# A new order and new layouts for the mixer of an encoder block on eight cores

## The edit

- "oth" projects only the four k heads of dilation 16 (128 matmuls of 512 columns) and the v of those heads. Instead of the other 1024 tokens of dilations 1 and 4 it normalises the 256 nearest neighbour tokens once (OXH) and stores them; the mixer reads them back (XH) and projects k (kh), v and the pool's edge (uh) from them.
- v is projected token-major: the tokens are the stationary operand, the weights of two heads the moving one with 256 columns. ScalarE evicts with a scale per token. No transposes are left. Norm factors per token come from 8 and 24 one-column matmuls of the squares.
- The rotary swap on TensorE and ScalarE's copy are gone: VectorE reads the projection's bank, with two 64-partition products that read the opposite half.
- The mixer begins with the pool channels and v, and attention steps are woven between halves of q and k projections. Dilation 16 has 8 query tiles of 128 in place of 2 of 8x64.
- The gains and squares of the own tokens are taken within "oth"; the memory input moves from the start of "oth" to the start of ffn 1 (own); the angle tables are made in small steps through ffn 1 (other), in a region of their own, and parked in DRAM. The weight queue's wait for them is gone.
- At the end, the first half's final norm runs beside the last down projections.

```diff
+    work = [('k', h, hf) for h in range(4) for hf in range(2)]
+    work += [('v', pr, u) for pr in range(2) for u in range(8)]
+    prep = [('prep', c, hf) for hf in range(2) for c in range(KC)]
+    for n, unit in enumerate(work):
+        yield unit
+        if n == 3:
+            yield ('halo',)
+        if n >= 4:
+            yield from prep[(n - 4) * 32 // 20:(n - 3) * 32 // 20]
...
+    for t in range(10):
+        if t < 8:
+            steps.append(('score', j, g, t))
+        if g == 0 and j and t < 2:
+            steps += [('merge', j - 1, 2 * t), ('merge', j - 1, 2 * t + 1)]
+        if t >= 2:
+            steps.append(('value', j, g, t - 2))
...
+def weave(bulk, held):
+
+    n = len(bulk)
+    for i, unit in enumerate(bulk):
+        yield unit
+        yield from held[i * len(held) // n:(i + 1) * len(held) // n]
...
+    yield from u(3)
+    yield from u(2)
+    yield from v(0, 0)[:6]
+    yield ('pw', 3)
+    yield from v(0, 0)[6:]
+    yield from u(1)
+    yield from v(1, 0)[:5]
...
+            bulk = []
+            if (j, g) == (1, 2):
+                bulk += v(0, 1)
+            if (j, g) == (2, 0):
+                bulk += v(1, 1)
+            if (j, g) == (2, 1):
+                bulk += v(2, 1)
+            bulk += [(kind, j, g, hf, part) for kind in 'qk' for hf in range(2) for part in range(2)]
+            if g < 2:
+                bulk.append(('kh', j, g))
+            yield from weave(bulk, held)
             held = att_steps(j, g)
-    yield from held
+    yield from weave([('wop', i) for i in range(3)], held)
+    for i in range(4):
+        yield ('merge', 3, i)
+        yield ('wop', 3 + i)
+    yield ('wop', 7)
+    for i in range(8):
+        yield ('wof', i)
+    for i in range(8, 32):
...
+            if i == 5:
+                yield ('mstat', 0, 0)
+            if i >= 6:
+                yield from MEMORY[(i - 6) * 64 // 82:(i - 5) * 64 // 82]
...
+    XN = {'f1o': XA, 'mixo': XA, 'f1w': XB, 'mixw': XB, 'crs': XB, 'f2': XB}
...
+        def project_v(key, ring, wts, tokens):
+
+            ps = next_bank(key, ring)
+            for k in range(KC):
+                flat = wts[k // 8][:].rearrange("p k c -> p (k c)")
+                ins = nc.tensor.matmul(ps[:, 0:256], tokens(k), flat[:, k % 8 * 256:(k % 8 + 1) * 256],
+                                       start=k == 0, stop=k == KC - 1)
             ins.then_inc(pe_done.h, pe_done.up(key))
...
-            elif st[0] == 'swap':
-                hd, hf = st[1:]
-                i = rope_index['ko', hd, hf] % 2
-                pe.wait_ge(act_done, act_done.at(('oqf', hd, hf)))
-                ps = next_bank(('oswap', hd, hf), 'M')
-                nc.tensor.matmul(ps[:], SWP[:], OQF[i][:], start=True, stop=True).then_inc(
...
+                kind, pr, u = st
+                if u == 0:
+                    wv = [weights(), weights()]
+                project_v(('ov', pr, u), 'F', wv, lambda k: tile_ap(XA[:, k, :], 2, u))
...
+            elif st[0] == 'uh':
+                g = st[1]
+                pe.wait_ge(xh_in, 16)
+                ps = next_bank(st, 'F')
+                for side, at in ((0, slice(248, 256)), (1, slice(0, 8))):
+                    for k in range(KC):
+                        ins = nc.tensor.matmul(ps[:, side * 8:side * 8 + 8], wt[:, k, :], XH[:, k, at],
+                                               start=k == 0, stop=k == KC - 1)
...
+            elif st[0] == 'kh':
+                project(st, 'A', wt, KC, lambda k: XH[:, k, :], 256)
+                used()
...
+                for n, kt in enumerate(kts):
+                    nc.tensor.matmul(ps[:, 0:128], VG[g][:, kt, cols], p[:, n * 128:(n + 1) * 128],
+                                     start=n == 0, stop=n == len(kts) - 1)
+                for n in range(len(kts)):
+                    ins = nc.tensor.matmul(ps[:, 128:256], ONB[:], p[:, n * 128:(n + 1) * 128],
+                                           start=n == 0, stop=n == len(kts) - 1)
...
+                nc.scalar.activation(out=OV[:, pr, u, :], in_=PS[bank_of[key]][:, 0:256], func=AF.Copy,
+                                     scale=RSTO[:, u:u + 1]).then_inc(act_done.h, act_done.up(key))
...
+        def memory_input():
+
+            for c in range(KC):
+                dve.wait_ge(mem_in[c // 2 % 4], 16 * (c // 8 + 1))
+                col = gain_col['mem'] * KC + c
+                V.tensor_scalar(out=MN[:, c, :], in0=MF[c // 2 % 4][:, c % 2, :], scalar1=GN[:, col:col + 1],
+                                scalar2=None, op0=ALU.mult).then_inc(dve_done.h, dve_done.up(('mn', c)))
+                if c:
+                    dve.wait_ge(act_done, act_done.at(('sqm', c)))
+                    own()
+                    V.tensor_tensor(out=ACM[:], in0=SQM[c % 2][:], in1=ACM[:], op=ALU.add).then_inc(
+                        dve_done.h, dve_done.up(('acm', c)))
...
+            if p == 1:
+                memory_input()
...
+                    if last and after == 'fin' and n == 20:
+                        inverse('fin', 0)
+                        own()
+                    if last and after == 'fin' and n > 20:
+                        for c in range((n - 21) * 16 // 11, (n - 20) * 16 // 11):
+                            final(c, 0)
...
-        def rotate(q, ps, cos, sin, t1, t2, out, key):
+        def rotate(key, ps, turned, cos, sin, t1, out, done, w):
+
+            dve.wait_ge(pe_done, pe_done.at(key))
             own()
-            V.tensor_tensor(out=t1[:], in0=q, in1=cos, op=ALU.mult).then_inc(dve_done.h, dve_done.up('t1'))
-            V.tensor_tensor(out=t2[:], in0=ps, in1=sin, op=ALU.mult).then_inc(dve_done.h, dve_done.up('t2'))
+            V.tensor_tensor(out=t1[:, 0:w], in0=ps[:, 0:w], in1=cos, op=ALU.mult).then_inc(dve_done.h, dve_done.up('t1'))
+            for low, high in ((0, 64), (64, 0)):
+                V.tensor_tensor(out=turned[low:low + 64, 0:w], in0=ps[high:high + 64, 0:w], in1=sin[low:low + 64],
+                                op=ALU.mult).then_inc(dve_done.h, dve_done.up('t2'))
+            emptied[key] = ('dve', dve_done.n)
             own()
-            V.tensor_tensor(out=out, in0=t1[:], in1=t2[:], op=ALU.add).then_inc(dve_done.h, dve_done.up(key))
+            V.tensor_tensor(out=out, in0=t1[:, 0:w], in1=turned[:, 0:w], op=ALU.add).then_inc(
+                dve_done.h, dve_done.up(done))
 
...
+            elif st[0] == 'halo':
+                rs = RS['mixo'][:, 0:256]
+                for c in range(KC):
+                    V.tensor_tensor(out=OXH[:, c, :], in0=XA[:, c, 0:256], in1=rs, op=ALU.mult).then_inc(
+                        dve_done.h, dve_done.up('oxh'))
+            elif st[0] == 'prep':
                 c, hf = st[1:]
+                dve.wait_ge(tab_out, 64)
+                dve.wait_ge(x_in[c][hf], 32)
+                gained('f1w', c, hf)
                 add_square('f1w', hf * KC + c, c, hf)
...
-                        if gi == 0 and p == 0:
-                            pool.wait_ge(dve_done, dve_done.at(('angle', 'w')))
-                        elif gi == 0:
```

More of the change, by code:

```diff
@@ L86, in oth_order @@
 def oth_order():
[L88 to L108, removed]
@@ new lines, in att_steps, with value_tiles, v, u @@
+    return steps
+def value_tiles(g):
+    return 10 if g < 2 else 8
+def weave(bulk, held):
[3 more added lines that the diff above has]
+        yield from held[i * len(held) // n:(i + 1) * len(held) // n]
+def mixer_order():
+    def v(g, pr):
+        return [('v', g, pr, t) for t in range(value_tiles(g))]
+    def u(g):
+        return [('u', g, 0), ('u', g, 1), ('uh', g)]
+    yield from u(3)
[5 more added lines that the diff above has]
+    yield from v(1, 0)[:5]
+    yield ('pw', 2)
+    yield from v(1, 0)[5:]
+    yield from u(0)
+    yield from v(2, 0)[:4]
+    yield ('pw', 1)
+    yield from v(2, 0)[4:]
+    yield ('pw', 0)
@@ L252, in program @@
     WD = [sb("wd%d" % i, [128, G, 128], BF16) for i in range(NWD)]
[L254 to L264, removed]
+    c_end = top[0]
+    top[0] = sg_at
+    SQG = [sb("sqg%d" % i, [128, 512], F32) for i in range(3)]
+    top[0] = b_at
     POSI = sb("posi", [128, 512], I32)
@@ new lines, in program @@
+    assert top[0] <= b_at + 32768
+    top[0] = c_at
+    COS = sb("cos1", [128, NT], F32)
+    SIN = sb("sin1", [128, NT], F32)
+    OV = sb("ov", [128, 2, 8, 256], BF16)
+    KST = [sb("kst%d" % i, [128, NT], BF16) for i in range(2)]
+    OT1 = sb("t1o", [128, 512], F32)
+    assert top[0] <= sg_at
+    top[0] = wd_at
+    OXH = sb("oxh", [128, KC, 256], BF16)
+    OSW = [sb("swo%d" % i, [128, 512], F32) for i in range(2)]
+    assert top[0] <= c_end
+    top[0] = a_at
+    ST = [sb("st%d" % i, [128, 4, 256], BF16) for i in range(2)]
@@ L289, in program @@
[L289 to L297, removed]
+    assert top[0] <= b_at
+    top[0] = a_at
+    VG = [sb("vg%d" % g, [128, (10, 10, 16)[g], 256], BF16) for g in range(3)]
+    XH = sb("xh", [128, KC, 256], BF16)
@@ L298, in program @@
```

(199 more changed lines are left out.)

943 lines of the change are left out of this document (427 added, 516 removed).

## What the kernel has to compute

```python
h = x + 0.5 * swiglu(rmsnorm(x), w_gate, w_up, w_down)          # ffn 1
z = rmsnorm(h) @ w_in        # pool channels 512 | q 1536 | k 1536 | v 1536
pool = pool_mean_minus_token(z_pool, windows=(2, 4, 8, 16)) @ pool_w * pool_scale
for g, (window, dilation) in enumerate(((128, 1), (512, 4), (2048, 16))):
    # 4 heads of 128, rotary q and k; a query sees keys with
    # |distance| <= window / 2, at multiples of the dilation
    out[g], lse[g] = banded_attention(rope(q[g]), rope(k[g]), v[g])
attn = sum(softmax(lse over g)[g] * out[g])                      # 4 heads, 512
h = h + concat([pool, attn]) @ w_out
h = h + cross_attention(rmsnorm(h), rmsnorm(mem))                # 256 memory tokens
h = h + 0.5 * swiglu(rmsnorm(h), ...)                            # ffn 2
return rmsnorm(h)
```

## Baseline

| what | value |
|---|---|
| median of 3 runs | 3975.67 us (3974.1 to 4248.89) |
| profiled execution: its own time | 3975.61 us |
| its span on the slowest core | 3974.5 us (all cores: 3960.2 to 3974.5) |
| TensorE busy | 3670.4 us, 92% |
| VectorE busy | 1544.0 us, 39% |
| ScalarE busy | 518.1 us, 13% |
| 160 to 180 us | TensorE busy 0.67 of 20 us, VectorE 17.12 |
| 1015 to 1035 us (start of "oth") | TensorE busy 0.49 of 20 us, VectorE 18.13 |
| 2300 to 2750 us (attention) | TensorE busy 370.69 of 450 us, VectorE 188.43, granted clock 0.93 |
| 2780 to 2880 us (pool, output projection) | TensorE busy 73.59 of 100 us, granted clock 0.88 |
| a product on VectorE, 128x512 float32 (L1054) | 692 ns |
| 16 last products of the final norm (L1305) | 10.69 us, the end of the chain of waits |

### Profiler output for the unedited kernel

How to read it: one execution, slowest core, us unless ns; L and a number is a source line. 1 busy time by engine, 2 the same in 40 slices (tenths; PEclk the granted TensorE clock), 3 DMA queues, 4 the chain that set the end, 5 groups by cost and what they waited for, 6 DMA issues and landing times.

```text
span 3974.5 us, 46187 instructions; the slowest of 8 cores (3960.2 to 3974.5 us)
## 1 busy us (share of the span) xinstructions
PE 3670.4 (92%) x17449; PEld 1729.9 (44%) x17794; DVE 1544.0 (39%) x2443; ACT 518.1 (13%) x893; POOL 339.6 (9%) x643
## 2 busy tenths in 40 slices
PE   6699999999799999999999988886799999999996
PEld 2244444444344545445445434443344444444442
DVE  5622322225446222222222644444556323223236
ACT  2000000001221100101001221111142000000011
POOL 0000000010000110111011000000000011000001
PEclk9899999999899999999999999998899999999998
DMA  6335454455545856757568432221304445343447
GB/s 152 60 62 84 71 83 77 78 93 115 122 84 94 145 85 110 130 86 125 103 104 138 83 58 54 53 58 29 80 27 80 72 83 93 67 87 51 86 76 168
DMA packets 140471, 348.25 MB, mean 88 GB/s; under 512 B 30688, under 2 KB 41056, under 8 KB 140000
## 3 DMA queue, kind: packets, MB, share of 16 engines
q0 software_dynamic: 91376, 291.61, 44.4%
q1 hardware_dynamic: 48880, 53.67, 4.4%
HBM read 609.54 MB, written 23.07 MB: 159 GB/s over the span
## 4 chain that ended last, share of the span: by engine, by line
PE 88%; DVE 6%; issue 3%; DMA 2%; ACT 1%; DVEq 0%; SPq 0%; POOL 0%; ACTq 0%; POOLq 0%
PE ps L490 55%; PE ps L526 23%; PE ps L437 4%; PE ps L674 1%; PE ps L605 1%; DMA wfm<-w1gu 1%; PE ps L537 1%; DVE XN L927 1%; PE ps L470 1%; PE ps L479 1%; DMA HB<-xT_oth 1%; DVE den L1199 1%; DVE HB L1305 1%; PE ps L575 1%; DVE RS L921 1%
## 5 line engine op out<-in xcount | busy, mean ns | idle before, releaser
L490 PE MATMUL ps<-XN,wfm 128*128 128x512 bf16 x10127 | 2293.7, 384 | 123.1 <-DMA wfm<-w1gu 48.9
L490 PEld LDWEIGHTS ps<-XN,wfm 128*128 128x128 bf16 x10368 | 1021.3, 99 | 1356.0 <-issue 195.5
L526 PE MATMUL ps<-actb,wd 128*128 128x512 bf16 x4140 | 909.2, 379 | 4.4
L526 PEld LDWEIGHTS ps<-actb,wd 128*128 128x128 bf16 x4224 | 413.2, 98 | 498.4
L992 DVE SCALAR_TENSOR_TENSOR HB<-ps,HB 128x512 f32<-128x512 f32 x384 | 265.6, 692 | 540.2 <-PE ps L526 522.0
L757 ACT ACTIVATE sg<-sg 128x512 f32<-128x512 f32 x264 | 166.0, 629 | 2264.8 <-DVE sg L965 2264.7
L965 DVE TENSOR_TENSOR sg<-ps,RS 128x512 f32<-128x512 f32 x264 | 182.1, 691 | 635.9 <-PE ps L490 635.4
L973 DVE TENSOR_TENSOR sg<-sg,ps 128x512 f32<-128x512 f32 x264 | 181.5, 687 | 625.7 <-PE ps L490 610.5
L977 DVE TENSOR_TENSOR actb<-sg,RS 128x512 bf16<-128x512 f32 x264 | 182.7, 692 | 28.6 <-DVE sg L973 1.4
L1321 POOL DMA_DIRECT2D wfm<-w1gu x176 | 93.9, 537 | 995.4 <-PE ps L490 972.6
L715 ACT ACTIVATE sqg<-HB 128x512 f32<-128x512 f32 x210 | 131.6, 630 | 267.9 <-DVE HB L992 157.0
(11 more groups left out here) (151 smaller groups left out, 1465.8 us busy)
## 6 DMA issues: line engine op xcount, KB each, us to landing
wfm<-w1gu POOLq DMA_DIRECT2D x176, 512.0 KB, 6.8
wd<-w1d POOLq DMA_DIRECT2D x128, 352.0 KB, 4.6
wfm<-w2gu POOLq DMA_DIRECT2D x88, 512.0 KB, 5.1
wfm<-win POOLq DMA_DIRECT2D x68, 512.0 KB, 5.5
wd<-w2d POOLq DMA_DIRECT2D x80, 352.0 KB, 5.6
HB<-xT_oth SPq DMA_DIRECT2D x32, 256.0 KB, 12.8
HB<-xT_own SPq DMA_DIRECT2D x32, 256.0 KB, 5.7
wfm<-wck POOLq DMA_DIRECT2D x16, 512.0 KB, 9.1
```

The source lines that it names most:

```text
L490: ins = nc.tensor.matmul(ps[:], wt[:, k, :], XN[:, k, hs(hf)], start=k == 0, stop=k == KC - 1)
L526: ins = nc.tensor.matmul(ps[:], wd[:, j, :], ACTB[j][:, hs(hf)], start=j == 0, stop=j == G - 1)
```

## Timing with the edit

Change in run time: -7.1%.

| | before | after |
|---|---|---|
| undisturbed runs | 3974.1 to 3978.9 us | 3688.3 to 3706.6 us, most at 3690 |
| ratio, 95% interval | | 0.9288, 0.927 to 0.9306 |
| profiled execution: time, span | 3975.61, 3974.5 us | 3690.53, 3689.5 us |
| TensorE busy | 3670.4 us | 3522.6 us |
| VectorE busy | 1544.0 us | 1546.6 us |

The kernel is 7.1% faster, some 285 us; 3650 us was forecast, with 3600 to 3710 us as the range. Times here and in the experiments are of undisturbed runs; in the others, four of the ten after the change (3785 to 4282 us), the cores of one die, sometimes of both, ran at a lower mean clock, down to 0.82.

What follows compares the result with a forecast made beforehand. The prediction took TensorE to bound the kernel. From 3976 us it took off some 370 us removed and put on about 50 us added, giving 3656, say 3650 us, with a range of 3600 to 3710 us.

Steps and rivals of the forecast that it cites:

- The stalled weight queue: In ffn 1 of the other tokens, TensorE's 38 us wait behind the weight queue held for the angle tables should go.
- The other-token stage, with the memory's input: Matmuls of 512 columns fall from 768 to the worth of 256; the 24 us wait for the memory's input should go.
- A new wait of about 20 us for VectorE: In the other-token stage, 55 us of TensorE work beside about 75 us on VectorE adds about 20 us of waiting.
- VectorE's work was put at 75 us: In the other-token stage: 32 gains, 31 sums and 8 rotations at four 692 ns operations, about 75 us together.
- The new wait at the start of the following ffn: The memory's input, ahead of the own feed-forward part, outlasts the eight free banks by perhaps 8 us.
- Swaps at 75 us and transposes at 29 us of TensorE: Removing the rotary swaps' float32 matmuls saves about 75 us, the transposes 29 us, with 38 us of idle time ahead of them.
- the weaving was to take most of 45 us of waits and late loads: In attention and its stage, weaving should take most of some 45 us of short waits and late loads.
- only 15 us of new waits were to come: In the mixer's attention, a rotation costs VectorE 2.8 us in place of 2.1, adding some 15 us of waits.
- The way to the slower side that the forecast named: In the mixer, 128 half-height products at 3.3 us instead of 0.69 lose some 335 us on VectorE: about 3990 us.
- The end: 14 us forecast: At the final norm, the last 16 products (10.69 us) stay, but the first half's leave the end: about 14 us.

Runs made afterwards that it cites:

- the first experiment: The kernel before, with all 22 gate and up tiles of ffn 1's first group issued ahead of the angle-table wait, not 16: 3943.9 us once, 3964 to 3970 us in six.

## Review

### Why the prediction was right in direction and 40 us too low

**The main cause.** The kernel gains 285 us because TensorE has less to do for the other tokens and waits less for the other engines. The largest single part is that it no longer projects k and v of dilations 1 and 4 for all 1024 other tokens: with the worth of those 512 matmuls of 512 columns put back alone, the new kernel took 3789 to 3793 us in place of 3690, about 100 us more, a third of the gain. The mixer pays part of that back with the worth of 128 matmuls, 28 us at 0.216 us each, for the 256 neighbour tokens. The other two thirds are, by the traces, swaps and transposes that are gone, and waits that are gone with the slower clock behind them.

**By stages.** The terms of the forecast come to gains of 38 us (ffn 1 of the other tokens), 145 us (the other-token stage with the memory's input), about 120 us (mixer) and 14 us (end). Measured were 43, 151 (170 less 19 in the following ffn), 106 and 11 us. The output projection and the scores after it lost 26 us, and the forecast had no term for them. That is the largest single part of the 35 to 40 us by which it was off; the mixer is the next.

**The stalled weight queue (38 us forecast): right.** The stage is 43 us shorter. With the weight loads issued ahead of the queue's wait in the old kernel, and nothing else changed, the stage became 34 us shorter on the cores whose granted clock did not fall to 0.81. Two cores lost 28 us of that again to such a clock, so the whole kernel took 3944 us in one run and 3964 to 3970 us in six.

**The other-token stage, with the memory's input (about 145 us net forecast): right in sum, not in its terms.** The stage went from 243.2 to 73.5 us. A new wait of about 20 us for VectorE was forecast in it; TensorE's waits for VectorE there are 7.6 us. VectorE's work was put at 75 us, but the gains, sums and rotations that the forecast listed take 59 us by their rows (0.48 and 0.69 us each). The new wait at the start of the following ffn was put at 8 us; it is 15.9 us, and the stage of the ffn is 19 us longer. What failed there was the placing: VectorE takes the memory's input, a DMA of 6.65 us included, before it reads the first PSUM bank of the ffn, and TensorE fills all eight and waits. With TensorE's work in the stage tripled, this wait was still 15.8 us, so it is no backlog of VectorE. The memory's input was not tried in another place.

**Swaps at 75 us and transposes at 29 us of TensorE: too high.** First, the size was read off busy time. The chain of the old kernel has 0.86 us for a swap and 0.45 us for eight transposes, so 72 swaps are 62 us and 256 transposes 14 us. The Trainium skill, page Perfetto Trace Analysis, section Identifying the Most-Contended Engine, warns that matmul busy time is no good measure of how near a kernel is to the engine's limit, because matmuls are pipelined. This trace shows the same for single groups: 75 us busy against 62 us in the chain, and 29.5 against 14. Secondly, this work was not worth its own length in the woven attention. With the old rotary (ScalarE's copy, the swap on TensorE, two full products) put back into the new kernel alone, the time rose by 15 us, from 3690 to 3705, though its 64 swaps are worth 52 us at that pace. The change trades each swap for one more operation of VectorE (0.69 us, or 0.42 us for 256 columns), in a stretch where VectorE's delays are TensorE's waits.

**Attention, the step that failed in the mixer: the weaving was to take most of 45 us of waits and late loads, and only 15 us of new waits were to come.** In the old attention stretch TensorE's waits for VectorE's sums over the value products (num, den) and for the masked weights (pt) came to 42 us; in the new one those for the sums (nd), for the masked weights and for rotated keys (kg) are 50 us. Finer weaving took none of it away: with attention steps let in as coarsely as before, the kernel took 3695 to 3697 us against 3690. What sets these waits, as two runs suggest, is how many PSUM banks stand between TensorE's value products and VectorE, and what lies ahead of the freeing sum in VectorE's order. A third bank for the value products, taken from the scores, gave 3661 us, with VectorE's work unchanged; one VectorE product less per rotation (which leaves the swap of halves out) gave 3652 us. VectorE's load alone is not the limit: in the last such stretch (2470 to 2533 us) it is busy for 46 of 63 us.

**The way to the slower side that the forecast named did not come:** half-height products that read the opposite partitions were to take 3.3 us in the worst case, and took 0.69 us.

**The mixer's gain came from elsewhere.** Up to the output projection it is 106 us shorter, but TensorE's work is nearly the same: counted at 0.216 us for a matmul of 512 columns, 0.11 for one of 256 and 0.86 for a swap, it is only some 7 us less, since the neighbour tokens take the place of the swaps. The rest is waiting, and the clock that follows it (granted 0.90 on average before, 0.95 after). The old kernel waited 28.5 us for the single buffer of scaled v (vts) ahead of the transposes, 5.0 us for their eviction, 25.0 us for the pool sums and 15.8 us for a weight load held back until attention had ended. None of these is left after the change. That the mixer's sum came within some 15 us of its forecast is in part luck: swaps and transposes were put too high and the attention's waits stayed, while the clock, for which there was no term, gave some of it back. This split is read from the traces; pool order and v layout were not tried one by one.

**The end: 14 us forecast, 11 found; the output projection, left out: 26 us lost.** From the cross attention's output product to the end the kernel went from 1015.0 to 1004.2 us. But the output projection became 14 us longer and the scores after it 12 us: seven of its banks are filled ahead of attention's end, yet VectorE must first finish the last head's reciprocals (four of 1.76 us), then take each bank with about 2.0 us of work. Here is that pace in the chain of the kernel after: two of the reciprocals, then sums into the residual (HB) that start 2.0 us or multiples of it apart, and the last square sums at 2623.57 us, for which TensorE waits. It is read from this chain alone; no run changed it.

```profile
2557.01 1.76 DVE nd L1386
2559.39 1.76 DVE nd L1386
2561.82 1.69 PE ps L754 x7
...
2569.17 0.70 DVE HB L1398
2571.16 0.70 DVE HB L1398
2573.15 0.70 DVE HB L1398
...
2623.57 0.70 DVE ACC L1032
2624.41 3.54 PE ps L525 x16
```

### What to carry to other kernels

Work taken off the full engine is worth its length only where that engine does not already wait for the one that receives it: put the old part back alone, as here with the rotary (15 us for swaps worth 52 us), before crediting it. Size matmul groups by their pitch in the chain, not by busy time. Where an engine frees PSUM banks between long operations of its own, try one bank more for that ring; moving one bank from the scores to the value products was worth 29 us here, twice the rotary.

### What the runs showed of the hardware

VectorE's product that reads 64 partitions of a PSUM bank and writes the opposite 64 took 689 ns for 512 columns, the product of all 128 partitions 692 ns. So crossing to the other half cost nothing that shows here, and halving the height saved nothing: two halves cost twice one whole product.

```profile
L1199 DVE TENSOR_TENSOR sw<-ps,SIN 64x512 f32<-64x512 f32 x96 | 66.1, 689 | 3.0
...
L1197 DVE TENSOR_TENSOR t<-ps,COS 128x512 f32<-128x512 f32 x48 | 33.2, 692 | 39.1 <-PE ps L697 31.7 <-PE ps L716 4.6 <-DVE pt L1379 0.5
```

The Trainium skill, page Vector Engine (DVE) Microarchitecture Reference, section 3.8, says that an operation on 33 to 64 channels can write to partitions 0-63 or 64-127, wherever it reads. The trace agrees, by these rows.

A granted clock of 0.81, between the two usual levels, appeared in the profiles of two experiments. With the early release of the weight queue it held on cores 4 and 5, for 162 us from 186 us of core 5's span, with TensorE fully busy in it and after it. With the coarse weaving it held on cores 0 and 1, in two parts of 43 and 102 us on core 0, between which TensorE waited 16 us at a clock of 0.50. Matmuls lengthened from 379 to 437 ns, and core 5 ended the stage 28 us after core 1 (last matmul at 995.7 against 967.4 us). The other cores of the same die kept 1.00 meanwhile, at the same work. This was not rare: in six of the seven runs of the first experiment that took 3944 to 3970 us one such pair (0 and 1, 2 and 3, or 4 and 5) had a mean clock of 0.967 or 0.968, and the others 0.973 to 0.977; in seven runs of the old kernel (3975 to 3980 us) no pair shows it, and why is open. The Trainium skill, page TensorE: Matmul & The Clock Gate, Part 1, tells of a peak-current limiter that takes a whole die to 13/16 of the clock and holds it while the load lasts. The value agrees (13/16 is 0.8125); in these two profiles it took two cores of a die and let go while they stayed busy, and the measurement decides. It moved the time of the first experiment by more than half of its effect, which is why that one is judged on the other cores.
